# q's weights right behind x in two halves; k's weights, gate weights and small rows later; the gate product and its chain behind q's products

## The diff under test

The two loads of `wg` and the small rows move behind k's load in the queue. q's chunk is loaded right behind x, as two halves of four row blocks each, on two semaphores. The products of q move ahead of the gate product, q's first half of tokens ahead of the second half of the spread of `rstd` (`rB 1`); VectorE drains q first and then runs the gate chain. The order of the banks follows. The first q product waits for both halves of the weights.

```diff
@@ psum_groups
-    g += [(("rB", 0), "s"), (("g",), "v"), (("rB", 1), "s")]
-    g += [(("q", j, n), "v") for j in range(H) for n in range(2)]
+    g += [(("rB", 0), "s"), (("q", 0, 0), "v"), (("q", 1, 0), "v"), (("rB", 1), "s")]
+    g += [(("q", 0, 1), "v"), (("q", 1, 1), "v")]
+    g += [(("q", j, n), "v") for j in range(2, H) for n in range(2)] + [(("g",), "v")]
@@ block.sync
             wi = w_in[0].rearrange("(c p) n -> p c n", p=P)
-            sp.wait_ge(s_const, 1)
-            sp.dma_start(wg[:, :, 0:H], wi[:, :, 4 * MW:4 * MW + H]).then_inc(s_wg, 16)
-            sp.dma_start(wg[:, :, 32:32 + H], wi[:, :, 4 * MW + H:4 * MW + 2 * H]).then_inc(s_wg, 16)
...
-            load_chunk("q")
+            wq = chunk("q").rearrange("p (c n) -> p c n", n=512)
+            sp.dma_start(wq[:, 0:4], wi[:, 0:4, 0:512]).then_inc(s_qhalf, 16)
+            sp.dma_start(wq[:, 4:8], wi[:, 4:8, 0:512]).then_inc(s_ring[0], 16)
+            load_chunk("k")
+            sp.wait_ge(s_const, 1)
+            sp.dma_start(wg[:, :, 0:H], wi[:, :, 4 * MW:4 * MW + H]).then_inc(s_wg, 16)
+            sp.dma_start(wg[:, :, 32:32 + H], wi[:, :, 4 * MW + H:4 * MW + 2 * H]).then_inc(s_wg, 16)
             sp.dma_start(gate_i, b_igate.rearrange("a h -> h a"), allow_slow_non_contiguous=True).then_inc(s_small, 16)
...
-            load_chunk("k")
             sp.dma_start(bufnat, state_pool[0].rearrange("b r c -> (b r) c")).then_inc(s_state, 16)
@@ block.vector
+            def turned_in(name, j, n):
+
+                dst, scale = (qT, float(P) ** -0.5) if name == "q" else (kT, 1.0)
+                c = slice(TH * n, TH * n + TH)
+                b = full_bank(dve, name, j, n)
+                drain("v", dve.scalar_tensor_tensor(out=dst[:, j, c], in0=b[:, 0:TH], scalar=scale, in1=rB[:, c],
+                                                    op0=ALU.mult, op1=ALU.mult), name, j, n)
+
+            wait_drained(dve, "rB", 0)
+            turned_in("q", 0, 0)
+            turned_in("q", 1, 0)
             wait_drained(dve, "rB", 1)
+            turned_in("q", 0, 1)
+            turned_in("q", 1, 1)
+            for j in range(2, H):
+                for n in range(2):
+                    turned_in("q", j, n)
+
             dve.wait_ge(s_rstd, NT)
             b = full_bank(dve, "g")
...
-            for name, dst, scale in (("q", qT, float(P) ** -0.5), ("k", kT, 1.0)):
...
+            for j in range(H):
+                for n in range(2):
+                    turned_in("k", j, n)
@@ block.tensor
             spread_rstd(0, range(NP_))
-            wait_drained(pe, "x1T", NT - 1, 0)
+
+            def turned_out(name, j, n):
+
+                w = chunk(name).rearrange("p (c n) -> p c n", n=512)
+                b = free_bank(pe, name, j, n)
+                reduce_over(b[:, 0:TH], lambda c: w[:, c, P * j:P * j + P], lambda c: xT[:, c, TH * n:TH * n + TH], KT
+                            ).then_inc(filled, 1)
+
+            pe.wait_ge(s_qhalf, 16)
+            chunk_in(pe, "q")
+            wait_drained(pe, "x1T", 2, 1)
+            turned_out("q", 0, 0)
+            turned_out("q", 1, 0)
+            spread_rstd(1, (NP_,))
             wait_drained(pe, "x1T", NT - 1, 1)
+            turned_out("q", 0, 1)
+            turned_out("q", 1, 1)
+            for j in range(2, H):
+                for n in range(2):
+                    turned_out("q", j, n)
             pe.wait_ge(s_wg, 32)
             b = free_bank(pe, "g")
...
-            spread_rstd(1, (NP_,))
-            for name in ("q", "k", "u"):
+            for name in ("k", "u"):
                 chunk_in(pe, name)
...
+                        turned_out(name, j, n)
```

More of the change, by code:

```diff
@@ L418, in decoder_step @@
         s_ring = [sem("s_ring0"), sem("s_ring1")]
-        s_wg = sem("s_wg")
+        s_wg, s_qhalf = sem("s_wg"), sem("s_qhalf")
         s_state = sem("s_state")
@@ L2029, in _ @@
             ins.then_inc(filled, 1)
-            spread_rstd(1, (NP_,))
-            for name in ("q", "k", "u"):
+            for name in ("k", "u"):
                 chunk_in(pe, name)
-                w = chunk(name).rearrange("p (c n) -> p c n", n=512)
                 for j in range(H):
                     for n in range(2):
-                        b = free_bank(pe, name, j, n)
-                        reduce_over(b[:, 0:TH], lambda c: w[:, c, P * j:P * j + P],
-                                    lambda c: xT[:, c, TH * n:TH * n + TH], KT).then_inc(filled, 1)
+                        turned_out(name, j, n)
             pe.wait_ge(s_state, 32)
```

## The program it belongs to

```python
h = _rmsnorm(x, norm_mix_g)
z = jnp.einsum('btd,dc->btc', h, w_in).astype(f32)
q, k, v, o = (z[..., i * W:(i + 1) * W] for i in range(4))          # W = 512
i_pre = z[..., g0:g0 + H] + b_igate                                 # g0 = 4 * W, H = 4
log_f = jax.nn.log_sigmoid(z[..., g0 + H:g0 + 2 * H] + b_fgate)
u = z[..., g0 + 2 * H:]
h_a, C, n, m = _mlstm(heads(q) * DH ** -0.5, heads(k), heads(v), i_pre, log_f, C0, n0, m0)
h_b, buf = _pool_mixer(u, buf0, start_pos, w_pool, pool_scale)
x = x + jnp.einsum('btc,cd->btd', mix, w_out)
x = x + _moe(_rmsnorm(x, norm_ffn_g), ...)      # 64 experts, top-8, and a shared one
x = x + (p @ w_ple_proj) * sigmoid(_rmsnorm(x, norm_ple_g) @ w_ple_gate)
```

## Where the time went without the edit

| | us |
|---|---|
| median of 3 executions | 1015.6 (1012.25, 1015.6, 1019.2) |
| the profiled execution (span) | 1012.6 |
| TensorE busy in it | 956.0 (94%) |
| chain that ended last: TensorE / DMA | 65% / 23% |

### One profiled run, no edit

How to read it: one execution, slowest core, us unless ns; L and a number is a source line. 1 busy time by engine, 2 the same in 40 slices (tenths; PEclk the granted TensorE clock), 3 DMA queues, 4 the chain that set the end, 5 groups by cost and what they waited for, 6 DMA issues and landing times.

```text
span 1012.6 us, 16171 instructions
## 1 busy us (share of the span) xinstructions
PE 956.0 (94%) x5994; PEld 418.5 (41%) x5994; DVE 425.3 (42%) x1218; ACT 147.3 (15%) x360; POOL 347.6 (34%) x444
## 2 busy tenths in 40 slices
PE   7999999999999899999999987979998999989996
PEld 5777655665554333233222332323232222333442
DVE  4311222345568534443344434233433343432885
ACT  4000023411022111000001100001000010103232
POOL 7000321310145544453444444334434344440132
PEclk9999999999999999999999998989998999999999
DMA  9033214222179799999999999999999999988932
GB/s 284 3 94 105 83 64 131 84 73 84 39 250 381 295 340 408 413 409 410 414 412 412 414 413 413 406 391 402 413 405 398 374 413 410 412 316 346 422 133 84
DMA packets 76115, 297.50 MB, mean 294 GB/s; under 512 B 15622, under 2 KB 26062, under 8 KB 49149
## 3 DMA queue, kind: packets, MB, share of 16 engines
q1 hardware_dynamic: 60133, 258.68, 65.5%
q0 software_dynamic: 15904, 37.79, 9.7%
HBM read 276.56 MB, written 31.50 MB: 304 GB/s over the span
## 4 chain that ended last, share of the span: by engine, by line
PE 65%; DMA 23%; issue 4%; DVE 4%; POOL 2%; SPq 1%; DVEq 1%; ACT 0%; POOLq 0%; ACTq 0%
PE bank L1991 22%; PE bank L2334 18%; DMA arena<-in_ex_w 9%; PE bank L2329 8%; DMA arena<-xs_dram,slot 6%; PE bank L2429 5%; DMA ring<-in_ex_w 5%; PE bank L2174 2%; PE bank L1997 2%; POOL arena L992 2%; DMA arena<-y_dram 1%; DMA ring<-in_w_in 1%; PE bank L2098 1%; PE bank L2088 1%; PE bank L2138 1%
## 5 line engine op out<-in xcount | busy, mean ns | idle before, releaser
L2334 PE MATMUL bank<-arena 128*32 128x512 f32 x1440 | 269.4, 605 | 9.9 <-issue 5.2
L992 POOL DMA_INDIRECT arena<-xs_dram,slot x192 | 207.6, 1081 | 69.4 <-issue 57.7
L2334 PE MATMUL bank<-ring,arena 128*32 128x512 f32 x864 | 212.6, 606 | 5.2 <-DMA arena<-in_ex_w 5.1
L1008 POOL DMA_INDIRECT y_dram<-arena,outrow x46 | 47.1, 1024 | 269.2 <-DVE slot L1751 217.1
L2334 PE MATMUL bank<-xT,arena 128*32 128x512 f32 x576 | 114.7, 604 | 5.3 <-DMA ring<-in_ex_w 5.3
L2334 PEld LDWEIGHTS bank<-arena 128*32 128x32 f32 x1440 | 67.3, 111 | 110.9 <-issue 103.8
L1765 DVE STREAM_TRANSPOSE arena<-arena 128x1024 f32<-128x1024 f32 x48 | 59.7, 1244 | 88.7 <-DMA arena<-xs_dram,slot 88.5
L1991 PE MATMUL bank<-xT,ring 128*128 128x288 f32 x384 | 93.4, 406 | 0.8 <-DMA ring<-in_w_in 0.8
L2334 PE MATMUL bank<-mixpj,arena 128*32 128x512 f32 x384 | 84.7, 594 | 0.0
L1991 PEld LDWEIGHTS bank<-xT,ring 128*128 128x128 f32 x384 | 72.9, 190 | 21.0 <-DMA ring<-in_w_in 1.0
L2334 PEld LDWEIGHTS bank<-ring,arena 128*32 128x32 f32 x864 | 50.9, 111 | 49.7 <-issue 43.6
(11 more groups left out here) (421 smaller groups left out, 1239.7 us busy)
## 6 DMA issues: line engine op xcount, KB each, us to landing
arena<-in_ex_w SPq DMA_DIRECT2D x78, 1024.0 KB, 21.9
ring<-in_ex_w SPq DMA_DIRECT2D x50, 1024.0 KB, 26.8
xT<-in_ex_w SPq DMA_DIRECT2D x28, 1024.0 KB
mixpj<-in_ex_w SPq DMA_DIRECT2D x24, 1024.0 KB, 20.2
arena<-y_dram SPq DMA_DIRECT2D x18, 1024.0 KB, 11.0
wide<-in_ex_w SPq DMA_DIRECT2D x12, 1024.0 KB, 25.6
ring<-in_w_in SPq DMA_DIRECT2D x5, 2048.0 KB, 8.3
ring<-in_w_out SPq DMA_DIRECT2D x2, 2048.0 KB, 8.6
```

The source lines that it names most:

```text
L992: pool.indirect_dma_start(xg[b][:, 256 * a:256 * a + 256], None, xs_quarter, bass.IndirectOffsetOnAxis(slot[k][:, a:a + 1], 0), bounds_che ...
L1008: pool.indirect_dma_start(y_dram, bass.IndirectOffsetOnAxis(outrow[b][:, 0:1], 0), og[b], None, bounds_check=K * T - 1, oob_is_err=False). ...
L2334: ins = pe.matmul(b[t, :], lhs[:, t], rhs(home(own if lane < 3 else common)), start=start, stop=stop)
```

## Timing with the edit

Run time stayed within half a per cent, up by 0.48%.

| | before | after |
|---|---|---|
| median, us (11 executions each) | 1015.6 (1012.25 to 1019.2) | 1020.38 (1017.88 to 1023.86) |
| the profiled execution, us | 1012.6 | 1017.7 |
| q, k, u and the gate product finished, us | 18.04 + 93.39 = 111.43 | 117.04 |

The ratio of after to before is 1.0048, 95% interval 1.0033 to 1.0063: the kernel is slower, by about 4.8 us. The profiled spans differ by 5.1 us, and TensorE finishes the projections of q, k and u with the gate product 5.6 us later. So the loss is made in the first 117 us, and the stages behind are shifted by it.

A forecast was written before the change was run, and what follows sets the result against it. TensorE was taken to bound the first 111 us: q starting near 14.2 us ends the stage 0.7 us later, at 13 us 0.5 us sooner, and later stages only shift. Forecast 1016 us, between 1011 and 1020 us.

The forecast's parts named there:

- the price of moving these products: On TensorE, the gate product (4.08 us) and second spread of rstd (0.43 us) move behind the start of q's products.
- The wait for q was already mostly filled: Before q's products on TensorE, 4.08 and 0.43 us of work fill the wait; moving pays if q starts by 13.5 us.
- x is through shortly before 9 us: In the load queue, q's 2.1 MB follow x at 396 GB/s in 5.3 us, so q starts near 14.2 us.
- The products then run as long as before: On TensorE, the products for q, k and u run 93.39 us without a gap once q has landed.
- The gate chain on VectorE stays hidden: The 14 us VectorE chain, now behind q, hides behind k's products, which fill eight banks of 3.9 us each.
- The way to a slower kernel: q's halves land near 18 us, k and x sharing engines; moved work adds 4.5 us, 1020 us; over 1% slower 0.03.

The follow-up runs named there:

- another execution with the same loads: Changed kernel plus nine extra 128x128 products on TensorE while it waits for q's weights; 1017.7 us, ratio to the kernel before 1.0027.

## Afterwards

### Why the prediction was wrong

The main cause of the slower kernel (1020.38 against 1015.6 us, ratio 1.0048, 1.0033 to 1.0063) is the new order of the products. The gate product (4.01 us) and the second spread of rstd (0.36 us) used to run while TensorE had to wait for q's weights. Now they stand behind the start of q's products and are paid in full, and the wait they leave is idle time that also brings the lower clock. With the new product order alone, on the old loads, the kernel took 1021.52 us (ratio 1.0058, 1.0043 to 1.0073). With the old product order, the gate weights left ahead of q, and q's halves and k's weights moved ahead of the small rows, it took 1014.39 us (0.9993, 0.9977 to 1.0009).

The prediction had the price of moving these products nearly right, 4.5 us against the measured 4.37. The step that failed is when q's weights come, 17.23 instead of 14.2 us, and beside it a term that it put at nothing, the lower clock behind the wait, 2.06 us.

- **The wait for q was already mostly filled, and the move pays only if q starts by 13.5 us.** Right. This is the arithmetic of the loss: each of the five profiled executions with the gate product behind q started q between 15.41 and 17.68 us, and each ended the stage later than 111.43 us.
- **x is through shortly before 9 us, q's 2.1 MB follow at 396 GB/s, and q starts near 14.2 us.** Wrong, by 3.0 us, the largest miss: q started at 17.23 us. I had put the 153 GB/s between 8 and 10 us down to the small packets of the gate weights alone, and expected the full rate without them. The changed kernel still moved only 250 GB/s there. With nothing queued behind x and q, it was 234 GB/s from 8 to 11.25 us, with mostly large packets and busy engines. Nor was x through by 9 us in the changed kernel's profile: TensorE waited for its fourth tile until 10.95 us. Besides, x and q are 4.46 MB, and the changed kernel had moved 5.25 MB by 17.2 us (0.04 up to 2 us, then 1.99, 0.92, 1.06 and 1.24 up to 8, 11.25, 14 and 17.2 us): some 0.8 MB of k went ahead of q's end. With k held back until q was in, q still started only at 16.45 us. In another execution with the same loads only some 0.3 MB of k had gone ahead (4.78 MB moved by 15.41 us), and q started at 15.41 us. Both parts are shown, packets of k ahead of q's end and a slow stretch before 11.25 us; how the 3.0 us divide between them stays open.
- **The products then run as long as before, 93.39 us.** Wrong, by 2.06 us. I had asked only whether TensorE would wait, not what the wait does to the clock: after 2.91 us without work, the granted clock stood at 0.50, the 1.2 GHz level, from 18 to about 21 us, and the first two groups took 9.69 us. With extra products in that idle time the clock stayed at 1.00 and they took 8.00 us, and the kernel 1017.7 us. The Trainium skill, "TensorE: Matmul & The Clock Gate", Part 1, names these two levels and says that the clock falls when TensorE lacks work; the trace agrees, with 0.50 behind the idle time and 1.00 where it was filled.
- **The gate chain on VectorE stays hidden behind k's products.** Right: after the gate product TensorE ran 62.28 us in one piece.
- **The way to a slower kernel: q lands near 18 us because k shares the engines, the gate product and the spread come on top, 1020 us.** The time came out so, 1020.38 us, just beyond the upper end of my range. The sum was another one, though: q at 17.23 us saved 0.81 us, the moved products cost 4.37, and the clock 2.06, together 5.6.

By the Trainium skill, "DMA: Bandwidth & Descriptors", section "Queues, rings and completion order", each DMA engine takes its descriptors in ring order, but completion is not first in, first out per issuing engine. The trace agrees in so far as some 0.8 MB of k's load had moved before the last of q was in; which engines were ahead it does not show.

### What to carry to other kernels

Work that fills a wait is free where it stands, so before moving it behind the wait, work out how early the wait must end for the move to pay, and compare that with a transfer time taken from the same stretch of the trace rather than from its best rate. Where the move leaves TensorE idle, add the lower clock behind the idle time to the sum: here some 3 us of idle time cost 1.9 to 3.2 us more after it. And a chain's "issue" right behind one of several awaited transfers can be the wait for another of them: add up the landing times in the list of issues.

### What the runs showed of the hardware that was not expected

- The idle time of TensorE and what the clock cost behind it did not go together closely. A pair of groups takes 7.83 us at full clock (23.48 / 3); behind 2.9 and 3.3 us of idle time it took 9.69, behind 3.2 us 11.04, behind 4.9 us 10.91.
- Between 8 and 11.25 us the DMA engines moved only 234 to 294 GB/s in the four kernels without gate weights ahead of q, though most of their packets were large and they were busy all the time; from 11.25 to 14 us, 387 to 389 GB/s. What slows them there stays open. Holding back k (234 GB/s), or the small packets (245 GB/s), did not take it away.
